# Raw weights in a ring of four pairs, four raw slots for x, loads reordered, and the second tile's roots made before attention

**Profile.** The page is one execution under the profiler, slowest core; times in us unless marked ns, Lnnn a source line. Parts: engine busy times, 40 slices in busy tenths (PEclk is TensorE's granted clock), DMA queues, the critical chain, the costliest instruction groups (busy, mean ns, idle before and its releaser), DMA issues.

```text
span 607.7 us, 11205 instructions; the slowest of 8 cores (601.1 to 607.7 us)
## 1 busy us (share of the span) xinstructions
PE 566.3 (93%) x4164; PEld 534.8 (88%) x4164; DVE 372.0 (61%) x656; ACT 317.0 (52%) x594; POOL 316.4 (52%) x339
## 2 busy tenths in 40 slices
PE   6987778879999999999999999998999999999995
PEld 6986767759898988989899897998999999999994
DVE  3676353455545467976666897676767676654442
ACT  5573427335454545655445574564756666544430
POOL 5532233974536363738454458573988888700000
PEclk9997869979999999999999997998999999999997
DMA  7867635442516161432204212563786656226501
GB/s 176 231 175 209 191 82 159 99 115 66 148 54 156 53 156 53 105 87 71 70 3 105 106 68 90 161 209 132 223 255 229 224 177 210 82 88 195 183 14 70
DMA packets 37191, 80.22 MB, mean 132 GB/s; under 512 B 6800, under 2 KB 15376, under 8 KB 37008
## 3 DMA queue, kind: packets, MB, share of 16 engines
q1 hardware_dynamic: 37136, 79.49, 44.4%
HBM read 68.45 MB, written 1.05 MB: 114 GB/s over the span
## 4 chain that ended last, share of the span: by engine, by line
PE 58%; DMA 11%; POOL 8%; issue 7%; DVE 6%; ACT 5%; SPq 4%; POOLq 0%; DVEq 0%; ACTq 0%
PE proj L207 8%; PE proj L209 8%; PE proj L208 8%; PE turned L207 5%; PE turned L209 5%; PE turned L208 5%; DMA w_raw<-in_w_first 4%; DMA k_t<-k_tmp 4%; SPq L606 3%; PE z L1810 3%; POOL gate L807 2%; PE z L207 2%; PE z L208 2%; PE z L209 2%; PE z L1804 2%
## 5 line engine op out<-in xcount | busy, mean ns | idle before, releaser
L207 PE MATMUL proj<-x_hi,wk_hi 128*128 128x256 f32 x256 | 76.1, 297 | 5.2 <-DVE wk_lo L1284 5.0
L934 POOL TENSOR_TENSOR up_lo<-up_raw,up_hi 128x1024 fp32r<-128x1024 f32 x28 | 68.2, 2447 | 20.6 <-ACT up_hi L1199 20.4
L208 PE MATMUL proj<-x_lo,wk_hi 128*128 128x256 f32 x256 | 73.8, 288 | 0.0
L209 PE MATMUL proj<-x_hi,wk_lo 128*128 128x256 f32 x256 | 73.7, 288 | 0.0
L1035 ACT ACTIVATE gate<-z 128x512 f32<-128x512 f32 (+1 forms) x56 | 31.5, 563 | 67.1 <-PE z L1804 53.4
L803 POOL COPY carry<-keep 128x2 f32<-128x2 f32 (+1 forms) x56 | 12.4, 222 | 98.2 <-DVE keep L1359 54.3
L807 POOL TENSOR_TENSOR gate<-keep,gate 128x512 f32<-128x512 f32 (+1 forms) x56 | 62.9, 1124 | 0.3 <-issue 0.3
L207 PE MATMUL proj<-wv_hi,x_hi 128*128 128x512 f32 x128 | 55.0, 429 | 6.8 <-DVE wv_lo L1284 6.8
L207 PEld LDWEIGHTS proj<-x_hi,wk_hi 128*128 128x128 f32 x256 | 50.3, 197 | 6.3 <-DVE wk_lo L1284 5.6
L1361 DVE TENSOR_TENSOR_SCAN keep<-z,keep,here 128x256 f32<-128x256 f32 x64 | 46.1, 741 | 13.7 <-ACT z L1036 8.2
L759 POOL TENSOR_TENSOR x_lo<-x_raw,x_hi 128x512 fp32r<-128x512 f32 x36 | 46.3, 1291 | 15.3 <-ACT x_hi L983 15.3
(11 more groups left out here) (302 smaller groups left out, 1874.4 us busy)
## 6 DMA issues: line engine op xcount, KB each, us to landing
up_raw<-in_w_up SPq DMA_DIRECT2D x30, 512.0 KB, 4.6
wd_raw<-in_w_down SPq DMA_DIRECT2D x16, 704.0 KB, 5.8
w_raw<-in_w_first SPq DMA_DIRECT2D x36, 256.0 KB, 5.5
x_raw<-in_x_tiles SPq DMA_DIRECT2D x32, 256.0 KB, 2.9
k_t<-k_tmp SPq DMA_DIRECT2D x64, 128.0 KB, 2.4
x_tok<-in_x_tokens SPq DMA_DIRECT2D x14, 512.0 KB, 3.7
up_raw_more<-in_w_up SPq DMA_DIRECT2D x14, 512.0 KB, 4.4
wo_raw<-in_w_o SPq DMA_DIRECT2D x8, 512.0 KB, 3.9
```

Source lines behind the costliest of these rows:

```text
L207: pe.matmul(out, sh, mh, start=first and i == 0, stop=False)
L208: pe.matmul(out, sh, ml, start=False, stop=False)
L209: mm = pe.matmul(out, sl, mh, start=False, stop=last and i == n - 1)
L934: pool.tensor_tensor(m["up_lo"][:, i % 4], up_raw(i).rearrange("p (k f) -> p k f", k=KD), m["up_hi"][:, i % 4].bitcast(F32), ALU.subtract) ...
```

**Timings so far.**

| what | value |
|---|---|
| time, median of 3 runs | 610.98 us |
| profiled execution, its own time | 609.39 us |
| profiled execution, span of its slowest core | 607.7 us |
| spans of the 8 cores | 601.1 to 607.7 us |
| TensorE busy | 566.3 us (93%) |
| VectorE busy | 372.0 us (61%) |
| ScalarE busy | 317.0 us (52%) |
| GpSimd busy | 316.4 us (52%) |
| DMA, mean over the span | 132 GB/s |

**Reference program.**

```python
def reference(x, norm1_g, w_in, ...):          # x: (1, 2048, 1024), w_in: (1024, 2304)
    h = rmsnorm(x, norm1_g)
    proj = h @ w_in
    a_in = proj[..., :512]                      # u and v of the gated unit
    qkv  = proj[..., 512:2048]                  # 8 heads of 64, for q, k and v
    p_in = proj[..., 2048:]                     # pooling mixer
    y_a = chunked_sgu(a_in, ...)                # gelu, per-head rmsnorm of v, causal 128-chunks
    y_b = stick_breaking_attention(q, k, v)     # every query against all earlier keys
    y_c = causal_pool_mixer(p_in, ...)
    y = per_head_rmsnorm(concat(y_a, y_b, y_c)) * mix_norm_g
    x = x + y @ w_o
    x = x + conv_gated_ffn(rmsnorm(x, norm2_g), w_up, conv_w, conv_b, w_down)
    return rmsnorm(x, final_g)

def _stick_breaking_block(qb, k, v, q_start):
    z = einsum('bhtd,bhsd->bhts', qb, k) * 64 ** -0.5
    log_1m = where(mask, log_sigmoid(-z), 0.0)
    tail = cumsum(log_1m, reverse=True) - log_1m
    att = where(mask, exp(log_sigmoid(z) + tail), 0.0)
    return einsum('bhts,bhsd->bhtd', att, v)
```

**Patch.** The raw ring of weights has eight slots, loaded in pairs of 512 KB from an input laid out in pairs; only the first pair comes as two loads. x has four raw slots for the core's own tokens, for tile 7, for the 128 tokens before each block (`X_PREV`) and for tile 6; the two added ones lie where y is kept later. The loads of the prefix are queued in another order, with x of tile 7 and all of w_k ahead of the move of q, and w_v ahead of the moves of k. The second pair of columns of k has a buffer `k_tmp1` of its own for tile 7. The token squares of tile 6, its mean, its inverse root and its spread over the columns move from steps 0 and 1 to the end of the prefix, and the copy of the transposed root from step 2 to step 1. The power for v moves from step 1 to step 5, its use on VectorE from steps 2 and 3 to steps 6 and 7. What is computed stays the same.

```diff
--- before.py
+++ after.py
@@ -67,7 +67,7 @@
 NUP = 4
 
 W_Q, W_UP, W_CTX, W_K, W_V, W_END = 0, 8, 16, 20, 28, 36
-WRING = 6
+WRING = 8
 ORDER = [6, 7, 0, 1, 2, 3, 4, 5]
 WARM = 14
 UP_RAWS = 6
@@ -292,7 +292,11 @@
     m.update(t)
     t, _ = lay(nc, at["v_t0"], [("v_sq", [P, 4, 256], F32)])
     m.update(t)
-    t, last = lay(nc, at["keep"], [("w_raw", [P, WRING, NHB * HD], F32), ("q_tmp", [P, 4, TOK], F32)])
+    raws = [("w_raw", [P, WRING, NHB * HD], F32), ("q_tmp", [P, 4, TOK], F32)]
+    t, last = lay(nc, at["keep"], raws)
+    m.update(t)
+    assert last <= b0
+    t, last = lay(nc, starts(at["keep"], raws)[1], [("k_tmp1", [P, 2, 2 * TW], F32)])
     m.update(t)
     assert last <= b0
 
@@ -307,6 +311,9 @@
     t, gate0 = lay(nc, b0, up)
     m.update(t)
 
+    t, last = lay(nc, y_sb0, [("x_more", [P, 2, KQ * FIRSTW], F32)])
+    m.update(t)
+    assert last <= y_sb0 + words([P, 2, FIRSTW]) + words([P, FIRSTW]) + words([P, 2, TOK])
     t, last = lay(nc, y_sb0, [("sum2", [P, 2, FIRSTW], F32), ("sum4", [P, FIRSTW], F32), ("window", [P, 2, TOK], F32), ("inv_count", [P, 2, TOK], F32)])
     m.update(t)
     assert last <= y_sb0 + words([P, NHB * TOK])
@@ -370,8 +377,8 @@
         wide_bc = [y_acc] + proj
 
 
-        g_loaded, gains_loaded, at_loaded, w_loaded = sem("g_loaded"), sem("gains_loaded"), sem("at_loaded"), sems("w_loaded", WRING)
-        xr_loaded = sems("xr_loaded", 2)
+        g_loaded, gains_loaded, at_loaded, w_loaded = sem("g_loaded"), sem("gains_loaded"), sem("at_loaded"), sems("w_loaded", WRING // 2)
+        xr_loaded, w0_loaded = sems("xr_loaded", XQ), sem("w0_loaded")
 
         table_ready, const_zero, const_ready, comb_ready, carry_ready, index_ready = (
             sem(n) for n in ("table_ready", "const_zero", "const_ready", "comb_ready", "carry_ready", "index_ready"))
@@ -435,8 +442,18 @@
         def x_width(X):
             return FIRSTW if X == X_OWN else TW
 
+        def raw_slot(X, q):
+
+            if q >= 2 and X >= NT - 2:
+                return m["x_more"][:, q - 2, 0:KQ * x_width(X)]
+            return m["x_raw"][:, q % 2, 0:KQ * x_width(X)]
+
         def x_raw(X, q):
-            return m["x_raw"][:, q % 2, 0:KQ * x_width(X)].rearrange("p (k t) -> p k t", k=KQ)
+            return raw_slot(X, q).rearrange("p (k t) -> p k t", k=KQ)
+
+        def k_parts(e):
+
+            return m["k_tmp1"] if e == 1 else m["k_tmp"]
 
         def x_squares(X):
             return m["xo_sq"] if X == X_OWN else m["xp_sq"] if X == X_PREV else m["xk_sq"]
@@ -571,13 +588,14 @@
         def _(sp):
             def load_x(X, q):
                 i = quarter(X, q)
-                if i >= 2:
-
-                    sp.wait_ge(xhi_done, i - 1)
-                    sp.wait_ge(xlo_done, i - 1)
-                    sp.wait_ge(xsq_done, min(i - 1, len(SQ_TILES) * XQ))
+                back = XQ if X >= NT - 2 or (X == NT - 3 and q < 2) else 2
+                if i >= back:
+
+                    sp.wait_ge(xhi_done, i - back + 1)
+                    sp.wait_ge(xlo_done, i - back + 1)
+                    sp.wait_ge(xsq_done, min(i - back + 1, len(SQ_TILES) * XQ))
                 src = io["x_first"][q] if X == X_OWN else io["x_prev"][q] if X == X_PREV else io["x_tiles"][X, q]
-                sp.dma_start(m["x_raw"][:, q % 2, 0:KQ * x_width(X)], src).then_inc(xr_loaded[q % 2], 16)
+                sp.dma_start(raw_slot(X, q), src).then_inc(xr_loaded[q], 16)
 
             def load_tokens(X, b):
                 i = token_block(X, b)
@@ -586,9 +604,17 @@
                 sp.dma_start(m["x_tok"][:], io["x_tokens"][X, b]).then_inc(tok_loaded, 16)
 
             def load_w(w):
+                pair, slot = w // 2, w % WRING
+                if w % 2:
+                    return
                 if w >= WRING:
-                    sp.wait_ge(w_split, w - WRING + 1)
-                sp.dma_start(m["w_raw"][:, w % WRING], io["w_first"][w]).then_inc(w_loaded[w % WRING], 16)
+                    sp.wait_ge(w_split, w - WRING + 2)
+                if w == 0:
+                    halves = io["w_first"][pair].rearrange("p (a n) -> p a n", a=2)
+                    sp.dma_start(m["w_raw"][:, 0], halves[:, 0]).then_inc(w0_loaded, 16)
+                    sp.dma_start(m["w_raw"][:, 1], halves[:, 1]).then_inc(w_loaded[0], 16)
+                    return
+                sp.dma_start(m["w_raw"][:, slot:slot + 2].rearrange("p a n -> p (a n)"), io["w_first"][pair]).then_inc(w_loaded[pair % (WRING // 2)], 16)
 
             def move_k(J):
 
@@ -602,54 +628,44 @@
                     for a in range(2):
                         dst = k_t[T % 2][a * HD:(a + 1) * HD, 4 * (J % 4):4 * (J % 4) + 4, :]
                         dst = dst.rearrange("p (j o) t -> p j o t", o=2)[:, :, odd].bitcast(F32)
-                        src = m["k_tmp"][odd * HD:(odd + 1) * HD, a].rearrange("p (j t) -> p j t", j=2)
+                        src = k_parts(e)[odd * HD:(odd + 1) * HD, a].rearrange("p (j t) -> p j t", j=2)
                         sp.dma_start(dst, src).then_inc(k_moved, 16)
 
-            sp.dma_start(m["g1"][:], io["g1"]).then_inc(g_loaded, 16)
             for q in range(XQ):
                 load_x(X_OWN, q)
                 load_w(2 * q)
-                load_w(2 * q + 1)
-            for w in range(W_UP, W_CTX):
+                if q == 0:
+                    sp.dma_start(m["g1"][:], io["g1"]).then_inc(g_loaded, 16)
+            for w in range(W_UP, W_K, 2):
                 load_w(w)
-            for half in range(2):
-                load_x(NT - 1, 2 * half)
-                load_x(NT - 1, 2 * half + 1)
-                load_w(W_CTX + 2 * half)
-                load_w(W_CTX + 2 * half + 1)
-            sp.dma_start(m["inv_count"][:], io["inv_count"]).then_inc(count_loaded, 16)
-            for w in range(W_K, W_K + 4):
+            for q in range(XQ):
+                load_x(NT - 1, q)
+            for w in range(W_K, W_V, 2):
                 load_w(w)
+            for q in range(XQ):
+                load_x(X_PREV, q)
             sp.wait_ge(q_split, 2)
             for odd in range(2):
                 rs, other = slice(odd * HD, (odd + 1) * HD), slice((1 - odd) * HD, (2 - odd) * HD)
                 src, dst = (m["q_t"][some].rearrange("p (j o) a t -> p o j (a t)", o=2)[:, odd].bitcast(F32) for some in (rs, other))
                 sp.dma_start(dst, src).then_inc(q_moved, 16)
+            load_w(W_V)
+            load_w(W_V + 2)
             sp.dma_start(m["query_at"][:], io["query_at"]).then_inc(at_loaded, 16)
-            for w in range(W_K + 4, W_V):
-                load_w(w)
-            for half in range(2):
-                load_x(X_PREV, 2 * half)
-                load_x(X_PREV, 2 * half + 1)
-                load_w(W_V + 2 * half)
-                load_w(W_V + 2 * half + 1)
             load_w(W_V + 4)
-            load_w(W_V + 5)
-            load_x(NT - 2, 0)
-            load_x(NT - 2, 1)
+            load_w(W_V + 6)
+            load_tokens(NT - 2, 0)
             move_k(0)
-            load_w(W_V + 6)
             move_k(1)
-            load_w(W_V + 7)
-            load_x(NT - 2, 2)
-            load_x(NT - 2, 3)
-            load_tokens(NT - 2, 0)
+            for q in range(XQ):
+                load_x(NT - 2, q)
+            load_tokens(NT - 2, 1)
+            sp.dma_start(m["inv_count"][:], io["inv_count"]).then_inc(count_loaded, 16)
             sp.dma_start(m["sgu_g"][:], io["sgu_g"].to_broadcast([P, 256])).then_inc(sgug_loaded, 16)
             for n, src in (("g2", "g2"), ("g_mix", "g_mix"), ("g_final", "g_final"), ("conv", "conv"), ("pool_scale", "pool_scale")):
                 sp.dma_start(m[n][:], io[src]).then_inc(gains_loaded, 16)
             load_x(NT - 3, 0)
             load_x(NT - 3, 1)
-            load_tokens(NT - 2, 1)
             load_tokens(NT - 3, 0)
 
             for n in range(FIRST[0] + 3):
@@ -781,8 +797,8 @@
             def low_k(J):
                 _, e = k_job(J)
                 pool.wait_ge(k_high, e + 1)
-                low = m["k_tmp"][:, 1]
-                pool.tensor_tensor(low.bitcast(F32R), low, m["k_tmp"][:, 0], ALU.subtract).then_inc(k_split, 1)
+                low = k_parts(e)[:, 1]
+                pool.tensor_tensor(low.bitcast(F32R), low, k_parts(e)[:, 0], ALU.subtract).then_inc(k_split, 1)
 
             def bring_carry(n):
 
@@ -869,13 +885,14 @@
                 low_x(X_PREV, q)
             low_k(0)
             low_k(1)
-            inverse_rms(X_PREV)
             low_x(NT - 2, 0)
             low_x(NT - 2, 1)
+            inverse_rms(X_PREV)
+            low_x(NT - 2, 2)
+            low_x(NT - 2, 3)
+            inverse_rms(NT - 2)
             bring_carry(0)
             bring_carry(1)
-            low_x(NT - 2, 2)
-            low_x(NT - 2, 3)
 
             for n in range(NU + AV_LAG):
                 J = job_before(n)
@@ -891,7 +908,6 @@
                 if X is not None and s == mean_step(X):
                     inverse_rms(X)
```

(72 more changed lines are left out.)

**Estimate beforehand.** The prediction took the kernel, where the change acts, to be bound by loads and short chains. Its terms of -11, -4 and +1 took 14 us off 610.98, giving 597 us, range 589 to 606.

**Outcome.** The edit saved 2.4% of the run time.

| | before | after |
|---|---|---|
| time, median | 610.93 us | 596.0 us (594.99 to 596.65, 4 runs) |
| ratio | | 0.9756, 95% interval 0.9737 to 0.9776 |
| profiled execution, slowest core | 607.7 us | 594.4 us |
| span of core 4 in it | 607.7 us | 591.3 us |
| TensorE busy, each on its slowest core | 93% | 94% |

The kernel is 2.4% faster.

A forecast was written before the change was run, and what follows sets the result against it.

The forecast's parts named there:

- The prefix is bound by late loads, not by bandwidth: 50 to 90 us: weight loads stand behind the moves of q and k; TensorE idles 11.8 us, DMA engines busy 56%.
- wv whole near 68 us, instead of 85: Prefix: 12.6 MB at 201 GB/s takes 63 us, ScalarE's and VectorE's splits follow by some 4 us.
- Attention 10 us earlier, -11 for the loads and +1 for g1: Start of attention: 11 us gained by earlier loads, about 1 us lost as g1 queues behind the first weights.
- the 6 us that were kept back: Start of attention: second tile's tokens and x come after k's moves, Gelu and first sigmoids wait; only 11 us counted.
- The start moves the wrong way by 1 us: 10 to 50 us: TensorE is 93% busy, only its start moves, about 1 us later, as g1 queues behind weights.
- -4 us in the steps for the early roots, the power and k_tmp1: 100 to 130 us, chain from x_tok to the 16 score matmuls: these three take out about 4 us.
- The early roots: 100 to 130 us: roots made early, one of three edits together taking about 4 us out of the chain.
- the strongest way to a slower time: ScalarE's queue: token squares ahead of k and Gelu wait for loads behind the k moves, delaying attention; 616 us.
- What is saved before 150 us reaches the end: 150 to 590 us: TensorE busy 434.62 of 440 us, untouched, so earlier savings reach the end nearly whole.
- The clock: 50 to 90 us: TensorE at 0.74 of the clock, several us lost in matmuls at the lower clock.

**Why the prediction was right.**

It forecast 597 us and the change took 596.0. The main cause of the gain is the order in which SyncE issues the loads. With the loads of the change alone (ring, pairs, four slots of x and the new order, and not the moves of work between steps and the second buffer for k), the kernel stood 8.7 us below the kernel before (598.3 against 607.1 us, mean span of the cores); with the same slots and the same 512 KB pairs but the old order of loads it stood only 2.1 below (605.0). The order is worth 6.7 us of 16.0 (607.1 to 591.1), more than any other single part. That the sum came out so near is in part luck, as errors in it cancel.

- **The prefix is bound by late loads, not by bandwidth.** Right: the prediction had the weights standing behind the move of q and the move of k. On core 4 of the kernel before, ScalarE waited 8.37 us for the second half of `wk` (the weights of k) and 6.51 for the last chunk of `wv` (those of v), while the DMA engines were busy 56% between 50 and 90 us. That last chunk was issued at 80.77 us, behind the moves of k, though its slot had been free since the second split of `wv` ended at 68.71:

```profile
54.29 0.72 ACT L973 ACTIVATE wk_hi<-w_raw,g 128x512 fp32r<-128x512 f32 x1 [8.37 <-DMA w_raw<-in_w_first]
...
67.97 0.74 DVE L1284 SCALAR_TENSOR_TENSOR wv_lo<-w_raw,g,wv_hi 128x512 fp32r<-128x512 f32 x1
...
77.81 2.91 SPq L606 DMA_DIRECT2D k_t<-k_tmp  x4
80.77 0.59 SPq L591 DMA_DIRECT2D w_raw<-in_w_first  x1
...
83.72 0.72 ACT L973 ACTIVATE wv_hi<-w_raw,g 128x512 fp32r<-128x512 f32 x1 [6.51 <-DMA w_raw<-in_w_first]
```

  After, the last pairs are issued by 56.64 us and the share is 71%; with eight slots and the old order it was 72%, so the share alone does not tell a good order from a bad one. Of the two moves, the one of q weighs more with eight slots: in the old order ScalarE waited 11.2 to 13.4 us for the second half of `wk`, issued behind it, and not at all for the last pair of `wv`, as a wait for k held it longer. The Trainium skill, "DMA: Bandwidth & Descriptors", in its section on the anatomy of one DMA, says that DMA engines do not wait on semaphores and that the wait happens on the issuing sequencer before dispatch. The trace agrees: with eight slots and the old order the last pair was issued at 72.00 us, only once SyncE was through the wait for the first move of k, issued at 69.40.
- **wv whole near 68 us, instead of 85.** Too early by 5 us: the last split starts at 72.2 us in the mean and takes 0.74. The step counted landings and 4 us of splits and left out that these splits share queues with other waits. ScalarE's queue holds the token square of tile 6, which waits for tokens, ahead of six of the eight copies of `wv`. With the roots moved back to the steps the last split started at 70.5 us.
- **Attention 10 us earlier, -11 for the loads and +1 for g1.** Right in size: the first sigmoid comes at 87.7 instead of 97.0 us, 9.4 earlier. But two errors cancel in it. `wv` gained 9.7 us in the mean (the start of its last split, 81.9 to 72.2) and not 17, and the 6 us that were kept back because x and tokens of tile 6 now come after the moves of k came to 0.3. Those waits are there, 6.26 us for x on core 4 after the change, but the kernel before had the like of them, 5.14 us for x of the same tile. The gain is also a balance of terms that the sum did not have. The loads alone bring the first sigmoid to 87.4, the second buffer for k (with the power moved, which by itself did not change this mark by more than it varies) to 84.6, and the early roots back to 87.7. ScalarE on core 4 after the change shows the waits, with the idle time in brackets:

```profile
62.80 1.06 ACT L1013 ACTIVATE x_tok<-x_tok 128x1024 f32<-128x1024 f32 x1 [3.41 <-DMA x_tok<-in_x_tokens]
...
74.94 0.63 ACT L1003 ACTIVATE x_hi<-x_raw 128x512 fp32r<-128x512 f32 x1 [6.26 <-DMA x_raw<-in_x_tiles]
...
80.55 1.06 ACT L1013 ACTIVATE x_tok<-x_tok 128x1024 f32<-128x1024 f32 x1 [1.81 <-DMA x_tok<-in_x_tokens]
...
82.29 1.28 ACT L1117 ACT_TABLE_LOAD   x1
```

- **The start moves the wrong way by 1 us.** Right. The first product of q started at 8.7 us before and at 10.0 after, in the mean of cores 4 to 7. ScalarE's first copy of x waited for g1, which now lands behind the first weights:

```profile
7.55 0.69 ACT L1003 ACTIVATE xo_hi<-x_raw 128x584 fp32r<-128x584 f32 x1 [5.25 <-DMA g<-in_g]
```

  That copy started at 5.98 us before, for its x. The 6.7 us of the order include this change of place. g1 first with the rest of the new order was not tried.
- **-4 us in the steps for the early roots, the power and k_tmp1.** The total was near, 5.0 us measured (28.4 to 23.3 us from the first sigmoid to the scores of tile 6), but one of the three was put in the wrong place. The power is 2.8 us of it: put back at step 1, it ran 2.92 us right ahead of k's low part. The early roots are 1.9. k_tmp1 is nothing there: with a single buffer the step part was 23.2 us. It acts in the prefix, where VectorE with a single buffer waited 8.79 us for the first move of k with the splits of `wv` behind it. The kernel then stood 4.6 us above the change. These 4.6 hold beside the early roots, whose token square holds up k: with neither the early roots nor the second buffer the wait was 5.89 us. The first reading took that wait for a part of the k chain and overlooked what is queued behind it.
- **The early roots.** The inverse roots of tile 6, made ahead of attention, were counted as part of the gain, and the strongest way to a slower time was their token squares, at 616 us. The mechanism is there: 3.1 us ahead of the first sigmoid. It is far smaller than feared and about cancels the 1.9 us that the roots give back in the steps, and with the roots at the steps again the kernel stood at 591.2 us, the change at 590.9 to 591.1.
- **What is saved before 150 us reaches the end.** Right: from the scores of tile 6 to the end the kernel before took 479.5 us, the change 480.0, and every kernel with a part undone 479.4 to 481.7. Effects of 1 to 2 us can be lost in that.
- **The clock.** Half expected: the sum had no term for it. The prediction spoke of several us lost in matmuls at the lower clock. The mean granted clock between 50 and 90 us rose from 0.74 to 0.96 on core 4, and what that alone gave was not measured. Rows of the kernel before show what the lower level costs: matmuls of 512 columns started 0.43 us apart at 86.93 us, after TensorE had waited 3.97 and 2.81 us for splits of `wv`, and 0.23 us apart at 89.19, once it had been fed without a break:

```profile
86.93 0.43 PE proj L207
...
89.19 0.23 PE proj L207
```

  512 columns in 0.43 us are 1.19 a nanosecond and in 0.23 us 2.23: these are the levels of 1.2 and 2.4 GHz. The Trainium skill, "TensorE: Matmul & The Clock Gate", Part 1, names the same two states, with the low one as the default when the engine idles; the trace agrees, as the clock rose when the waits went, with nothing changed in the matmuls.

**What to carry to other kernels.**

In a queue that issues in program order, look for a load whose slot is free but which stands behind a wait for something else, here the second half of `wk` behind the move of q. With eight slots the order of the loads was worth 6.7 us, three times the 2.1 that the deeper ring and the larger transfers gave. Not every load that stands wrong costs something: the last pair of `wv`, issued behind the move of k, still landed before it was wanted, so look for the engine that waits for it. Do the same for the engines: a wait that looks like part of one chain (the scaling of k for its buffer, the square for its tokens) costs what is queued behind it, so read the timeline of the engine behind each wait and not only the chain. Work moved ahead of a start has to be cheaper there than where it was; the early roots gave 1.9 us and took 3.1.

**What the runs showed of the hardware.**

- An elementwise power on GpSimd cost far more for each column than a subtraction: 128x16 took 2.92 us and 128x2 about 0.70, some 0.16 us for each further column, while a subtraction of all of 128x512 took 1.29.
- Four kernels with quite different starts took 479.5, 481.7, 481.4 and 480.0 us from the scores of tile 6 to the end (the kernel before, the one with the loads alone, the one with the roots back at the steps, the change). Their means differ by at most 2.2 us, though their loads fall at other places of the dense stretch.
